# A product of constants in the attention steps, with 128 columns in place of 256

### Which function is being tuned?

```python
def diff_attn_block(q, k, v, lam):           # part "c": 4 heads, q and k in two maps of 32 channels
    s = jnp.einsum('bqhmd,bkhmd->bhmqk', q, k).astype(jnp.float32) * q.shape[-1] ** -0.5
    p = jax.nn.softmax(s, axis=-1)
    pd = p[:, :, 0] - lam * p[:, :, 1]
    return jnp.einsum('bhqk,bkhd->bqhd', pd.astype(v.dtype), v)
...
def one_chunk(args):                         # second block, layer M1: 16 heads of 64 channels
    ...
    sc = jnp.einsum("bqhd,bkhd->bhqk", qc, kc, preferred_element_type=jnp.float32) * scale + bias
    sc = jnp.where(valid[None, None, None, :], sc, -1e30)
    p = jax.nn.softmax(sc, axis=-1).astype(vc.dtype)
    return jnp.einsum("bhqk,bkhd->bqhd", p, vc)
```

### Which lines change?

The product of constants writes 128 columns of the PSUM bank, from the first 128 columns of the constants, in place of 256. The number of products, their place in the order and all waits are as before.

```diff
             def keep_busy(dst):
 
 
-                pe.matmul(dst[:, 0:256], ones, cst[:, 0:256], start=True, stop=True)
+                pe.matmul(dst[:, 0:128], ones, cst[:, 0:128], start=True, stop=True)
```

### Where does the old version spend its time?

One profiled execution on the slowest core, in us unless ns is written; L12 is line 12 of the kernel. 1 busy time (PEld: TensorE's weight loads), 2 busy tenths in 40 slices (PEclk: granted clock), 3 DMA queues, 4 the chain that ended last, 5 costly groups with the idle time before them and its releaser, 6 DMA issues.

```text
span 1766.4 us, 28630 instructions
## 1 busy us (share of the span) xinstructions
PE 1697.9 (96%) x11818; PEld 1522.1 (86%) x11818; DVE 1300.6 (74%) x1844; ACT 825.5 (47%) x1185; POOL 181.0 (10%) x160
## 2 busy tenths in 40 slices
PE   6999999999999999999999999969999999899999
PEld 3887776788788777988999999959999999699999
DVE  4788757887988877865578777796988778657453
ACT  3434642543234423545564545565636445456362
POOL 0323000111001100630110101021000020010000
PEclk9999999999999999999999999979999999999999
DMA  9532004233655556310347566535998856037552
GB/s 362 225 120 95 1 25 167 95 144 113 216 210 211 192 209 263 130 63 1 126 155 283 183 221 237 201 108 170 357 354 326 323 210 236 27 120 271 189 185 72
DMA packets 46577, 317.86 MB, mean 180 GB/s; under 512 B 5232, under 2 KB 6256, under 8 KB 12272
## 3 DMA queue, kind: packets, MB, share of 16 engines
q1 hardware_dynamic: 45936, 312.68, 48.9%
q0 software_dynamic: 512, 3.35, 0.5%
HBM read 314.96 MB, written 1.05 MB: 179 GB/s over the span
## 4 chain that ended last, share of the span: by engine, by line
PE 82%; DVE 10%; ACT 3%; issue 2%; POOL 2%; DMA 1%; DVEq 0%; ACTq 0%
PE PM L1579 22%; PE PM L1580 22%; PE PM L1581 22%; PE PO L1878 3%; PE PM L1838 2%; DVE acc L1020 2%; DVE wlo L986 2%; PE PX L1862 2%; PE PX L1749 1%; PE PO L1771 1%; DMA raw<-in_wl 1%; PE PX L1552 1%; PE PX L1804 1%; PE PO L1775 1%; DVE Hlo L1477 1%
## 5 line engine op out<-in xcount | busy, mean ns | idle before, releaser
L1579 PE MATMUL PM<-Hhi,whi 128*128 128x256 f32 (+1 forms) x1686 | 528.1, 313 | 6.3 <-DVE Hlo L1407 2.1
L1581 PE MATMUL PM<-Hhi,wlo 128*128 128x256 f32 (+1 forms) x1686 | 523.2, 310 | 0.0
L1580 PE MATMUL PM<-Hlo,whi 128*128 128x256 f32 (+1 forms) x1686 | 523.1, 310 | 0.0
L986 DVE TENSOR_TENSOR wlo<-raw,whi 128x2048 fp32r<-128x2048 f32 (+2 forms) x199 | 437.6, 2199 | 89.7 <-ACT whi L690 89.2
L690 ACT ACTIVATE whi<-raw 128x2048 fp32r<-128x2048 f32 (+3 forms) x204 | 365.4, 1791 | 141.5 <-PE PM L1581 94.8
L1579 PEld LDWEIGHTS PM<-Hhi,whi 128*128 128x128 f32 x1686 | 323.7, 192 | 35.5 <-issue 13.9
L1581 PEld LDWEIGHTS PM<-Hhi,wlo 128*128 128x128 f32 x1686 | 323.7, 192 | 16.4
L1580 PEld LDWEIGHTS PM<-Hlo,whi 128*128 128x128 f32 x1686 | 323.9, 192 | 16.1 <-issue 0.2
L1579 PE MATMUL PM<-Ghi,whi 128*128 128x256 f32 (+1 forms) x864 | 266.4, 308 | 0.8 <-DVE X L1166 0.8
L1581 PE MATMUL PM<-Ghi,wlo 128*128 128x256 f32 (+1 forms) x864 | 263.3, 305 | 0.0
L1580 PE MATMUL PM<-Glo,whi 128*128 128x256 f32 (+1 forms) x864 | 263.2, 305 | 0.0
(11 more groups left out here) (219 smaller groups left out, 2294.2 us busy)
## 6 DMA issues: line engine op xcount, KB each, us to landing
raw<-in_ada SPq DMA_DIRECT2D x104, 1024.0 KB, 4.9
raw<-in_wm SPq DMA_DIRECT2D x93, 1024.0 KB, 5.1
raw<-in_wl SPq DMA_DIRECT2D x68, 1024.0 KB, 4.9
raw<-in_wl SPq DMA_DIRECT2D x32, 704.0 KB, 4.2
raw<-in_wm SPq DMA_DIRECT2D x5, 768.0 KB, 4.3
raw<-in_wm SPq DMA_DIRECT2D x4, 704.0 KB, 4.1
X<-in_x SPq DMA_DIRECT2D x1, 2048.0 KB, 12.0
bias<-in_bias POOLq DMA_DIRECT2D x1, 2048.0 KB, 9.7
```

The source lines that it names most:

```text
L986: dve.tensor_tensor(wslot(wlo, i, usize(u)), slot_raw(n, usize(u)), wslot(whi, i, usize(u)).bitcast(F32), ALU.subtract)\
L1579: pe.matmul(out, st_hi, mv_hi, start=first, stop=False)
L1580: pe.matmul(out, st_hi, mv_lo, start=False, stop=False)
L1581: return pe.matmul(out, st_lo, mv_hi, start=False, stop=last)
```

### What were the times without the change?

| | |
|---|---|
| median of 3 runs | 1766.47 us (1765.92 to 1771.95) |
| profiled execution | 1768.24 us, span 1766.4 us |
| mean granted TensorE clock | 0.988 |
| busy over the span | PE 96%, PEld 86%, DVE 74%, ACT 47%, POOL 10% |
| chain that ended last, by engine | PE 82%, DVE 10%, ACT 3% |
| `keep_busy` on PE (L1804) | 64 instructions (two for each product), 379/435/634 ns min/median/max |
| attention L0, L1, M1 | from about 157, 775 and 1508 us |

### What happened to the run time?

The edit hardly moved the run time (-0.31%).

The change took the time from 1768.97 us to 1764.18 us (medians of 8 executions each, taken together; 1765.92 to 1772.22 before, 1759.82 to 1765.56 after). The ratio is 0.9969 with a 95% interval of 0.9957 to 0.9981, so the kernel is faster by about 0.3%, which lies within half a per cent. Medians here hold every execution, while a ratio and its interval leave out those more than 1.5% above the fastest of their kernel (two with the product left out, one with 64 columns). The profiled execution took 1765.07 us with a span of 1763.3 us and a mean granted clock of 0.987.

The account below looks back on a forecast made before the run. The prediction took TensorE alone to bound the narrow steps, with room on VectorE and ScalarE. Its sum was 1766.5 - 5.0 (24 steps) - 0.3 (M1) + 0.3 (lost on the way), about 1761.5 us, range 1758.5 to 1769.0.

Parts of the forecast that it names:

- A step is bound by TensorE and gives 0.21 us: Narrow steps of L0 and L1: waits run through TensorE alone, 2.97 us a step; half the product's columns save about 0.21 us.
- The other 0.2 us of the product is a weight load that stays: Product of constants, 0.63 us: about 0.42 us streams columns; the other 0.2 is its weight load behind narrow scores and stays.
- All 24 steps give it, since VectorE has room: L0's 16 steps and L1's 8: 24 x 0.21 = 5.0 us, all on the path; VectorE's share 0.84 to about 0.90, not binding.
- M1 gives 0.3 us: Eight steps of M1, paced much by VectorE and ScalarE: 0.3 us off, though longer idle may deepen the clock's fall.
- 0.3 us lost on the way: After each attention TensorE binds again, so the gain should last; 0.3 us of it taken as lost.
- The strongest way to the other side, a falling clock: Narrow parts: clock falls to 1.2 GHz, ten steps add some 25 us, about 1787 us; slower by over 0.5% given 0.12.

### Why was the prediction right?

The prediction gave 1761.5 us from 1766.5, so a gain of 5.0 us, and no difference above half a per cent. Measured were 1764.18 us against 1768.97 of the kernel before in the same measurement, a gain of 4.8 us. That the two lie so close is in part luck. In the traces the 24 steps of the first two attentions gave 3.9 us and not 5.0, the attention of M1 lost 1.1 us where 0.3 were to be gained, and a second measurement of the same change put the medians 2.35 us apart (1765.66 against 1768.01). The mechanism held: TensorE's columns in those 24 steps are what was saved.

**The main cause.** In most steps of the differential attention (the "c" steps of L0 and L1) TensorE's own instructions follow each other without a gap, and the product of constants stands between the scores and the transposes. Its two passes stream 256 columns each; halving them took it from 0.63 to 0.42 us on the chain, and a long step, one over 512 key columns, from 2.97 to 2.76 us. By the start of the same instructions in both traces L0 gained 2.53 us and L1 1.37 us, together 3.9 us. With 128 columns in these two stages alone the kernel again gained 3.9 us there and its median fell by 4.3 us (ratio 0.9989, interval 0.9963 to 1.0016, as one of its ten executions was 22 us slower); with 512 columns each of the 24 steps grew by 0.43 us and the kernel was slower by 9.4 us.

**A step is bound by TensorE and gives 0.21 us: right.** The price was read from the transposes, 0.11 us for 128 columns (four times that is 0.44 us, and it took 0.42). It fitted for 128 columns, where the product got 0.21 us shorter, and for 512, where it got 0.43 us longer.

**The other 0.2 us of the product is a weight load that stays: right, though some of it goes with the product.** With the product left out in L0 and L1, the transposes took 0.59 us in place of 0.44 and the long step 2.49 us in place of 2.97 at full clock: 0.15 us had moved to the next instruction that loads a full array. These rows are of the kernel before (start us, us, engine, line):

```profile
166.64 0.59 PE L1838 MATMUL PM<-QT 32*128 32x512 f32 x2
167.16 0.30 PEld L1804 LDWEIGHTS PX<-cst 128*128 128x128 f32 x2 [0.76 <-issue]
167.16 0.70 PE L1804 MATMUL PX<-cst 128*128 128x256 f32 x2
167.48 0.57 PEld L1862 LDWEIGHTS PX<-cst,acc 128*128 128x128 f32 x4
```

The Trainium skill, "TensorE: Matmul & The Clock Gate", section "The mechanism", says that a weight load overlaps matmuls in flight only when it goes to other row groups. The trace agrees only in part. The product's load, on all 128 rows, began at 167.16 us, when the scores on 32 rows had 0.07 us left. But the transposes' load, on the same 128 rows as the product, began at 167.48 us, 0.38 us before the product's end at 167.86. There the measurement decides: not every weight load waits for the matmuls on its rows. That the product's load waits for the scores is read from these times, and why it does is not shown.

**All 24 steps give it, since VectorE has room: wrong by 1.1 us.** That was the term that was mis-sized: 24 x 0.21 = 5.0 us expected, 3.9 measured. Nineteen of the 24 steps gave the full 0.21 us. The five others gave 0.09 us at most or took up to 0.12 us back, together 0.1 us lost: at the beginning of each stage, around 178 us where the key range of L0 changes, and in the last step of L0. At the beginning the transposes wait for VectorE's combination of the maps (0.76 us of VectorE from 163.85 us in the chain after the change, then the transposes). The share of busy VectorE was read as 0.84 and forecast as 0.90; it came to 0.86, and still VectorE bound single steps. An average over 27 us hides them.

**M1 gives 0.3 us: not borne out.** The attention of M1, from its first scores to its last transposes, took 37.36 us before and 38.42 after. In the traces of the three kernels with 128 columns there it took 38.4, 38.7 and 38.4 us, and in those of the five with 256 it took 36.7 to 37.4. The former each had two low-clock stretches in it, the latter one each. The first of the two began before any product of constants in M1 had run, so the width in M1 isn't its cause. Whether the narrower product lets the second one come is open. The traces come close to a test: with 256 columns and one such stretch of 3.4 us at the first scores (in the traces without the product, and with 64 columns, in L0 and L1) M1 took 36.7 and 36.9 us and no second one came; with 128 columns in M1 alone it began 1 us behind the first scores, a second one of 6.8 us came, and M1 took 38.7 us. But these are single executions, and over ten executions the time with 128 columns in M1 alone was the same (ratio 0.9995, interval 0.9984 to 1.0006).

**0.3 us lost on the way: right in kind.** From the end of L0's "c" steps to the beginning of L1's attention, 570 us, 0.03 us of the gain was lost, as TensorE stays the bound. What is left over between the traces (0.13 us lost between L1 and M1, 0.56 us gained behind M1) falls mostly at low-clock stretches that lie at other places or are gone: by the same comparison about 0.6 us were lost near 840 us, and 0.9 us gained near 1190 us, where the kernel before had a stretch that the changed one had not.

**The strongest way to the other side, a falling clock: real with less of the product, and at 128 columns seen in two executions.** The prediction gave it a chance of 0.12 and 25 us. It called the product the only work on all 128 rows that is always there; the transposes and the value products use all 128 rows too, in every step, and still the clock fell without the product. None of the eight executions of the first measurement shows it. With the product left out in L0 and L1 the clock fell at 163.5 us for 47.8 us, steps took 4.65 us, L0 lost 15.6 us, and the median rose to 1778.72 us from 1768.67. The times of single executions, by the width in L0 and L1:

| columns | executions | over 1775 us |
|---|---|---|
| 256 | 60 | 0 |
| 128 | 28 | 2 (1785.49 and 1786.67 us) |
| 64 | 10 | 5 (1777.29 to 1792.86 us) |
| none | 8 | 5 (1778.65 to 1798.52 us), and one at 1774.7 |

For the width of 64 and for none a profile shows the fall in such an execution. The two at 128 columns have no profile, but their mean granted clocks are on record: 0.975 and 0.977, where the 26 others had 0.986 to 0.994. With a low level of half the full clock that makes about 89 and 82 us at the low level (an estimate: the span, times twice what the mean lacks to 1), in place of 21 to 49. So the clock did stay low for longer; in which stage isn't shown, and with two in 28 against none in 60 the narrower product as its cause isn't either: by chance alone both would fall to the 128 columns about once in ten times. For 64 columns and for none, with half or more of the executions, the cause is clear. One of the two is why the second measurement of the change gave only 0.9997 (0.9973 to 1.0022): the nine others have a mean of 1764.7 us, 3.3 below the 1768.1 of the kernel before. The gain of the usual execution is 3.9 us in the steps, and two in 28 lose some 21 us, 1.5 us on average.

### What carries over to other kernels?

An instruction whose result nothing uses still has its price where its engine binds, and that price is read from the chain: here 0.21 us for each 128 columns, and a fixed 0.2 us, of which 0.15 us only moved to the next weight load when the product was left out. A product that holds the clock up also pays something back, which a single profile doesn't show: look at the slowest of many executions and not only at the median, because taking too much away makes the kernel faster in half of its executions and slower by 9 us or more in the rest, as 64 columns did. Before counting a saving once for every step, look for the steps at the beginning of a pipeline, where another engine is last; the share of busy time doesn't tell them.

### What did the runs show of the hardware?

A busy TensorE doesn't bring the clock back by being busy. In L0, with the product left out there and in L1, TensorE was busy for 16.50 of 16.50, 15.00 of 15.00 and 16.00 of 16.00 us at a granted clock of 0.50, and returned to full clock only at 211.3 us, among the first steps of the windowed attention. The Trainium skill, "TensorE: Matmul & The Clock Gate", section "What's actually happening", has the clock at 1.2 GHz by default and at 2.4 GHz after sustained busy time; here the measurement differs, and it decides: instructions in flight without a gap weren't enough.

Nor does the busy time ahead of a fall tell of it. With 64 columns in L0 and L1 the clock fell in L1 at 776.7 us and stayed low for 34.1 us. These are the rows of the same instructions, ahead of that point, in the kernel before, after the change and with 64 columns (width, busy us of PE, PEld, DVE, ACT and POOL, granted clock, DMA share, GB/s):

```profile
778.04:781.54 3.50, 2.56 (x14) 1.27 (x14) 3.04 (x5) 2.56 (x9) 0.00 (x0) 1.00 0.00 0
775.61:779.11 3.50, 2.56 (x14) 1.28 (x14) 3.05 (x5) 2.77 (x9) 0.00 (x0) 1.00 0.00 0
773.20:776.70 3.50, 2.56 (x14) 1.24 (x14) 3.05 (x5) 2.81 (x9) 0.00 (x0) 1.00 0.00 0
```

TensorE was busy for 2.56 us in all three, and only in the last did the clock fall behind them. So what starts a fall isn't read from these rows. In L0 there was a difference: without the product TensorE was busy for 2.65 of the 3.50 us ahead of the fall at 163.5 us, and for 3.39 us in the same instructions after the change.

The same program went both ways on the same chip: with 64 columns five executions kept their times at 1763.68 to 1765.95 us, and in the profiled one, at 1777.29 us, L0 ran at 1.00 and L1, with the same kind of steps, at 0.50 for 34.1 us.
